# Experts as fp32 matmuls in four 32-column tiles, fed from a ring of 14 weight units

## The diff under test

The expert matmuls take fp32 operands directly, with no splits of weights or tokens. An expert has 96 slots, three groups of 32. Each (column block of 256, slot group) pair is a job, and four jobs run in the four 32-column tiles of the array; twelve jobs make three rounds over the same weight units. A step has 1024 hidden columns (the fourth and last 512). The weights land in a ring of 14 units: the six raw buffers and eight units over the freed split buffers. All eight experts, not seven, now return their outputs through `y_sent`. There are up to two more passes under branches, where there was one.

```diff
-STEPS = D_E // 512
-CAPACITY = P
+STEPS = 4
+WIDE = 1024
+LANES = 32
+GROUPS = 3
+CAPACITY = GROUPS * LANES
+PASSES = -(-T // CAPACITY)
-PER_EXPERT = 6 * STEPS
+PER_EXPERT = 42
+RING = 14
...
+        def ring(k):
+            n = k % RING
+            if n < RAW:
+                return raw[:, (MOE_U + n) % RAW, :]
+            m = n - RAW
+            if m < 2 * SPLIT:
+                m = (MOE_U + m // 2) % SPLIT + SPLIT * (m % 2)
+            return deep[:, m, :]
...
+            def load_ring(k, src, i, half):
+                first = isinstance(i, int) and i == 0
+                if not first or half or k >= RING:
+                    sp.wait_ge(ring_used, i * PER_EXPERT + (MOE_UNITS * half + k - RING + 1))
+                elif k < RAW:
+                    sp.wait_ge(lo_ready, MOE_U + k - RAW + 1)
+                else:
+                    sp.wait_ge(unit_used, MOE_U - SPLIT + min((k - RAW) // 2 + 1, SPLIT))
+                sp.dma_start(ring(k).rearrange("p (a b) -> p a b", a=src.shape[1]), src).then_inc(ring_landed[k % RING], 16)
+            def store_y(e, n):
+                sp.wait_ge(y_added, e * 3 + (3 * n + 4))
+                for d in range(4):
+                    for g in range(GROUPS):
+                        t, r = job(d, g)
+                        sp.dma_start(y_sent[bass.ds(e * CAPACITY + LANES * g, LANES), 256 * d:256 * d + 256],
+                                     y_e[LANES * t:LANES * t + LANES, y_at[r]:y_at[r] + 256]).then_inc(y_stored, 16)
...
+                def hidden(i, j):
...
+                    V.tensor_tensor(e_hid[:, 0:width], e_silu[:, 0:width], flat[:, UP:UP + width], ALU.mult).then_inc(e_hid_ready, 1)
+                def add_y(i, n):
...
+                        V.tensor_tensor(y_e[:, :], y_e[:, :], part, ALU.add).then_inc(y_added, 1)
...
-                expert(EXPERTS - 1, True)
-                add()
-                dve.wait_ge(h_added, half + 1)
+                dve.wait_ge(y_back_landed, 64 * (half + 1))
+                for t in range(TT):
+                    for n in range(2):
+                        combine(t, n)
...
-                            for hf in range(2):
-                                w = unit(pe, base + 6 * j + shift + 2 * k2 + hf, 4, i, PER_EXPERT)
-                                for k in range(4):
-                                    kk = 4 * hf + k
-                                    last = mm3(psum[:, k2, :], [a[:, kk, :] for a in (sel_hi, sel_lo)],
-                                               [a[:, k, :] for a in w], kk == 0, kk == KC - 1)
-                                last.then_inc(unit_used, 1)
+                def project(i, k, j, bank):
+                    units, a, width = (4, 2, 256) if j < STEPS - 1 else (2, 4, P)
+                    for r in range(GROUPS):
+                        for hf in range(units):
+                            if r == 0:
+                                landed_at(i, k + hf)
+                            w = ring(k + hf).rearrange("p (a b) -> p a b", a=a)
+                            for c in range(a):
+                                kk = a * hf + c
+                                for t in range(4):
+                                    block, g = (4 * r + t) // GROUPS, (4 * r + t) % GROUPS
+                                    last = M.matmul(flat[LANES * t:LANES * t + LANES, bank + width * r:bank + width * r + width],
+                                                    sel[:, kk, LANES * g:LANES * g + LANES], w[:, c, width * block:width * block + width],
+                                                    start=kk == 0, stop=kk == KC - 1)
+                            if r == GROUPS - 1:
+                                last.then_inc(ring_used, 1)
...
+                def down(i, k, j, r, start=True, stop=True):
...
+                            for t in range(4):
+                                d, g = (4 * r + t) // GROUPS, (4 * r + t) % GROUPS
+                                t_in, r_in = job(block, g)
+                                last = M.matmul(flat[LANES * t:LANES * t + LANES, DOWN + y_at[r]:DOWN + y_at[r] + 256],
+                                                eT[:, j, r_in * per + cc, LANES * t_in:LANES * t_in + LANES], w[:, c, 256 * d:256 * d + 256],
+                                                start=start and cf == 0, stop=stop and cf == (7 if j < STEPS - 1 else 3))
...
+                def expert(i):
...
+                    gate(i, 0, 0)
+                    up(i, 4, 0)
+                    gate(i, 8, 1)
+                    turn(i, 0)
+                    up(i, 12, 1)
+                    down_all(i, 16, 0)
...
+            for half in range(1, PASSES):
+                with pe.If(pe.value_load(most_i[0:1, 0:1], min_val=0, max_val=T) > CAPACITY * half):
+                    expert_pass(half)
```

More of the change, by code:

```diff
@@ L101, in hybrid_trunk, with fb, mb @@
         psum = ctx.enter_context(nc.psum_tensor("psum", [P, 8, 512], F32))
+        sb("to_line", [P, 16])
+        with ExitStack() as split:
+            def fb(name, shape, dt=F32R):
+                return split.enter_context(nc.sbuf_tensor(name, shape, dt))
+            w_hi = fb("w_hi", [P, SPLIT, UNIT])
+            w_lo = fb("w_lo", [P, SPLIT, UNIT])
+            fb("quarter_line", [P, 8], F32)
+            xT_hi = fb("xT_hi", [P, KC, T])
+            xT_lo = fb("xT_lo", [P, KC, T])
+            fb("rest_line", [P, 8], F32)
+            with ExitStack() as own:
+                def mb(name, shape, dt=F32):
+                    return own.enter_context(nc.sbuf_tensor(name, shape, dt))
+                gates = mb("gates", [P, 24, T])
+                tok = mb("tok", [P, TT, PT_N])
+                sbT = mb("sbT", [P, 4, T])
+                uv = mb("uv", [P, TT, 512])
+                qT = mb("qT", [P, 2, T])
+                kT = mb("kT", [P, 4, T])
+                att = mb("att", [P, HEADS, 384])
+                y_hi = mb("y_hi", [P, 3, 2, T], F32R)
+                y_lo = mb("y_lo", [P, 3, 2, T], F32R)
+                sgu_T = mb("sgu_T", [P, 4, P])
+                sgu_g = mb("sgu_g", [P, T])
+                small = mb("small", [P, 256])
+                posT = mb("posT", [P, 64])
+                biasT = mb("biasT", [P, LAYERS, 4])
+                w2k = mb("w2k", [P, 2, P])
+                w2v = mb("w2v", [P, 2, HD])
+                hid_cT = mb("hid_cT", [P, 2, 2, CMP_M])
+                kcT = mb("kcT", [P, CMP_M])
+                vc = mb("vc", [CMP_M, HD])
+                fold = mb("fold", [P, CMP_M])
+                pc = mb("pc", [P, 2, TT, 2, CMP_M])
+            with ExitStack() as own:
+                def mb(name, shape, dt=F32):
+                    return own.enter_context(nc.sbuf_tensor(name, shape, dt))
+                mb("ffn_to_line", [P, 16])
+                f_silu = mb("f_silu", [P, 512])
+                f_hid = mb("f_hid", [P, 512])
+                f_hi = mb("f_hi", [P, 2, 2, T], F32R)
+                f_lo = mb("f_lo", [P, 2, 2, T], F32R)
+                nought = mb("nought", [P, D])
         with ExitStack() as own:
@@ L117, in hybrid_trunk @@
[L117 to L142, removed]
+            deep = mb("deep", [P, RING - RAW, UNIT])
+            pick = mb("pick", [P, TT, CAPACITY])
             x_rows = mb("x_rows", [P, D])
             y_back = mb("y_back", [P, TT, 2, D])
[L145 to L151, removed]
+            sel = mb("sel", [P, KC, CAPACITY])
@@ L225, in hybrid_trunk @@
             sem("slots_ready"), sem("x_stored"), sem("x_rows_landed"), sem("y_stored"), sem("y_back_zero"), sem("y_back_landed"), sem("h_combined"))
[L226 to L231, removed]
+        gather_done, sel_ready = sem("gather_done"), sem("sel_ready")
+        ring_landed = [sem(f"ring_landed{n}") for n in range(RING)]
+        ring_used = sem("ring_used")
+        e_silu_ready, e_hid_ready, e_T, eT_ready, y_added, rest_step = (
+            sem("e_silu_ready"), sem("e_hid_ready"), sem("e_T"), sem("eT_ready"), sem("y_added"), sem("rest_step"))
         two_merged = sem("two_merged")
@@ L288, in hybrid_trunk, with job @@
         xT = (xT_hi, xT_lo)
+        def ring(k):
[6 more added lines that the diff above has]
+            return deep[:, m, :]
+        def job(block, group):
+            q = GROUPS * block + group
+            return q % 4, q // 4
+        gate_end, up_end = (4, 12, 24, 34), (8, 16, 28, 36)
+        flat = psum[:, :, :].rearrange("p b c -> p (b c)")
+        GATE, UP, DOWN, TURN = 0, 1024, 2048, 3072
+        y_at = (0, 512, 256)
+        down_end = (20, 32, 42)
         block = ctx.enter_context(nc.Block())
@@ L341, in expert_units @@
                           for w in (moe_w_gate, moe_w_up))
-                def down(e, j, u, k):
-                    for hf in range(2):
[L345 to L353, removed]
-                    if j:
[L355 to L371, removed]
@@ L372, in _ @@
-            expert_stream(0, MOE_U)
+                k = 0
+                for j in range(STEPS + 1):
```

(249 more changed lines are left out.)

174 lines of the change are left out of this document (51 added, 123 removed).

## The computation

```python
logits = (h @ router_w).astype(jnp.float32)
top_val, top_idx = lax.top_k(logits, TOP_K)          # TOP_K = 2 of 8 experts
wts = jax.nn.softmax(top_val, axis=-1)
gate = jnp.sum(jax.nn.one_hot(top_idx, N_EXPERTS) * wts[..., None], axis=-2)
a = jnp.einsum('nd,edf->nef', xc, w_gate)            # (8, 1024, 3584)
u = jnp.einsum('nd,edf->nef', xc, w_up)              # (8, 1024, 3584)
hid = jax.nn.silu(a) * u * gc[..., None]
y = jnp.einsum('nef,efd->nd', hid, w_down)           # (8, 3584, 1024)
```

## Where the time went without the edit

| | before |
|---|---|
| median of 3 runs | 1594.34 us (1591.11 to 1594.74) |
| profiled execution | 1594.88 us, span 1593.2 us |
| PE busy | 1542.9 us (97%), 8572 matmuls |
| DVE busy | 1181.8 us (74%) |
| ACT busy | 1023.5 us (64%) |
| PEclk | 0.98 before 630 us, 1.00 in the expert stage |
| transfers | 472.59 MB, mean 297 GB/s |
| chain that ended last | PE 89%, DVE 5%, ACT 3% |

### Its profile

The page is one execution under the profiler, slowest core; times in us unless marked ns, Lnnn a source line. Parts: engine busy times, 40 slices in busy tenths (PEclk is TensorE's granted clock), DMA queues, the critical chain, the costliest instruction groups (busy, mean ns, idle before and its releaser), DMA issues.

```text
span 1593.2 us, 22155 instructions
## 1 busy us (share of the span) xinstructions
PE 1542.9 (97%) x8572; PEld 1324.2 (83%) x8572; DVE 1181.8 (74%) x816; ACT 1023.5 (64%) x809; POOL 91.2 (6%) x104
## 2 busy tenths in 40 slices
PE   7999999999999999999999999999999999999995
PEld 6989789999899977887887887887887887887884
DVE  4555755454564666888888888888888888888895
ACT  4655553343575654777777777777777777777773
POOL 2110310000110032000000000000000000000200
PEclk9999999999999998999999999999999999999998
DMA  9664476545755355999999999999999999999992
GB/s 335 210 225 133 134 250 204 192 158 165 252 171 192 117 172 204 376 388 358 391 380 357 393 381 352 388 384 350 394 380 351 391 384 349 392 386 345 397 395 85
DMA packets 222196, 472.59 MB, mean 297 GB/s; under 512 B 7773, under 2 KB 61045, under 8 KB 222128
## 3 DMA queue, kind: packets, MB, share of 16 engines
q1 hardware_dynamic: 215408, 447.61, 77.4%
q0 software_dynamic: 6720, 24.06, 4.3%
HBM read 460.91 MB, written 11.01 MB: 296 GB/s over the span
## 4 chain that ended last, share of the span: by engine, by line
PE 89%; DVE 5%; ACT 3%; issue 1%; POOL 1%; DMA 0%; DVEq 0%; ACTq 0%; POOLq 0%
PE psum L271 28%; PE psum L273 28%; PE psum L272 27%; DVE w_lo L261 3%; PE psum L1601 2%; ACT w_hi L254 1%; POOL gates L467 1%; DVE hn L819 1%; ACT y_e L747 1%; PE psum L1303 0%; DMA gain<-in_norm_g 0%; PE psum L1541 0%; DVE xT_lo L827 0%; PE psum L1352 0%; ACT eT_hi L769 0%
## 5 line engine op out<-in xcount | busy, mean ns | idle before, releaser
L261 DVE TENSOR_TENSOR w_lo<-raw,w_hi 128x2048 fp32r<-128x2048 f32 (+1 forms) x424 | 965.1, 2283 | 238.4 <-ACT w_hi L254 237.2
L254 ACT ACTIVATE w_hi<-raw 128x2048 fp32r<-128x2048 f32 (+1 forms) x424 | 807.1, 1906 | 274.4 <-PE psum L273 262.4
L271 PE MATMUL psum<-w_hi,sel_hi 128*128 128x512 f32 x896 | 356.7, 398 | 9.4 <-DVE w_lo L261 7.1
L273 PE MATMUL psum<-w_hi,sel_lo 128*128 128x512 f32 x896 | 350.2, 391 | 0.0
L272 PE MATMUL psum<-w_lo,sel_hi 128*128 128x512 f32 x896 | 349.6, 390 | 0.0
L271 PE MATMUL psum<-xT_hi,w_hi 128*128 128x256 f32 (+1 forms) x800 | 227.1, 284 | 8.5 <-DVE xT_lo L827 8.5
L272 PE MATMUL psum<-xT_lo,w_hi 128*128 128x256 f32 (+1 forms) x800 | 224.8, 281 | 0.0
L273 PE MATMUL psum<-xT_hi,w_lo 128*128 128x256 f32 (+1 forms) x800 | 224.7, 281 | 0.0
L271 PEld LDWEIGHTS psum<-w_hi,sel_hi 128*128 128x128 f32 x896 | 168.6, 188 | 49.0 <-DVE w_lo L261 12.2
L273 PEld LDWEIGHTS psum<-w_hi,sel_lo 128*128 128x128 f32 x896 | 168.5, 188 | 36.2
L272 PEld LDWEIGHTS psum<-w_lo,sel_hi 128*128 128x128 f32 x896 | 168.9, 189 | 33.3
(11 more groups left out here) (281 smaller groups left out, 1325.8 us busy)
## 6 DMA issues: line engine op xcount, KB each, us to landing
raw<-in_moe_w_gate SPq DMA_DIRECT2D x112, 1024.0 KB, 7.0
raw<-in_moe_w_up SPq DMA_DIRECT2D x112, 1024.0 KB, 6.9
raw<-in_moe_w_down SPq DMA_DIRECT2D x112, 1024.0 KB, 7.1
raw<-in_w_in SPq DMA_DIRECT2D x36, 1024.0 KB, 6.2
raw<-in_ffn_w_gate SPq DMA_DIRECT2D x10, 1024.0 KB, 5.5
raw<-in_ffn_w_up SPq DMA_DIRECT2D x10, 1024.0 KB, 5.6
raw<-in_ffn_w_down SPq DMA_DIRECT2D x10, 1024.0 KB, 4.9
gates<-in_cmp_w POOLq DMA_DIRECT2D x4, 2048.0 KB, 12.8
```

Source lines behind the costliest of these rows:

```text
L254: nc.scalar.activation(w_hi[0:parts, u % SPLIT, 0:n], raw[0:parts, u % RAW, 0:n], ACT.Copy).then_inc(hi_ready, 1)
L261: nc.vector.tensor_tensor(w_lo[0:parts, u % SPLIT, 0:n], raw[0:parts, u % RAW, 0:n], w_hi[0:parts, u % SPLIT, 0:n].bitcast(F32), ALU.subtr ...
L271: nc.tensor.matmul(o, lhs[0], rhs[0], start=start, stop=False)
L273: return nc.tensor.matmul(o, lhs[1], rhs[0], start=False, stop=stop)
```

## Forecast, written ahead of the run

TensorE and the transfers were taken to bound the expert stage, both running full. From 1594 us, 54 us were gained there and 14 us added at the end: 1594 - 54 + 14 = 1554 us, range 1515 to 1615.

## Measured

The kernel now needs 4.2% more time.

The changed kernel takes 1662.12 us (median of 4 runs, 1656.62 to 1663.02) against 1594.54 us: a ratio of 1.042 with a 95% interval of 1.0392 to 1.0448. It is 4% slower where 2.5% faster was forecast. The profiled execution took 1656.62 us, span 1654.8 us.

The account below looks back on a forecast made before the run.

Parts of the forecast that it names:

- The tiled matmul records: Expert stage, TensorE: 48 records a weight unit at about 0.053 us each, 2.56 us a unit, 860 us for 336 units.
- The 0.213 us: Expert stage, TensorE: the time whose quarter was taken as about 0.053 us a record, four tiled records running at a time.
- TensorE was to want about 910 us: Expert stage: 860 us of records plus some 50 us of transposes and tiled/whole-array changes, instead of 964 us; gain about 54 us.
- slow case: Expert stage: records sustain only 0.058 us, weight loads or code loading stall each; 2.9 us a unit, about 1650 us.
- The transfers were to suffice: Expert stage: weights at 388 to 403 GB/s, 2.6 to 2.7 us a unit, about 860 us after the start, just enough.
- The last expert's way through memory: Kernel end: twelve stores, four indirect gathers, four combines and a second branch test were to add 14 us.
- The gathers: Kernel end, GpSimd: four indirect gathers of about 2.3 us, counted within the 14 us more.
- The branch tests: Kernel end: a second branch test was to be added, where one had taken 4 us; counted within the 14 us more.

## Looking back

### Why the prediction was wrong

The forecast was 1554 us, 40 us faster; the change cost 68 us. The main cause is that TensorE stands still for its own instructions. In the changed kernel's profile it idles 40 us at the seven jumps of its expert loop and 28 us in the 128-column steps, waiting for no engine and no weights that the profile shows; each of these 21 gaps ends 1.2 to 2.0 us after a 16 KB packet of instructions has landed. It loses 2.3 to 3.1 us more after each jump at a lower clock, 20 us in all. With the loop written out and three quarters of the weight traffic of experts 1 to 7 left out (the output is then another), the same matmuls have no such gap and the kernel takes 1564.5 us instead of 1662.1 us. The gaps and the lower clock, 88 us, are most of these 97.6 us.

Point by point:

- The tiled matmul records, of which four run at a time, were to cost about 0.053 us, 2.56 us a weight unit. This held: 192 records take 10.36 us, 0.054 us each and 2.59 us a unit, wherever no gap or lower clock comes in. The 0.213 us of which 0.053 is a quarter is in no row; in the trace four tiled records start within 0.02 us, and the fours 0.216 us apart.
- TensorE was to want about 910 us for the expert stage. This held as a demand: with no gaps an expert takes 113.4 us, and the stage took 909.6 us. It failed as a duration: the stage of the changed kernel took 1007.7 us, where it had been 964.4 us. The step that failed is the one from TensorE's work to the stage's time, since nothing in the sum was for the supply of instructions. It also took every unit as 24 matmuls of 256 columns; four units of each expert are 48 of 128 columns, the same work for TensorE in twice the code. The forecast named code loading only as a part of its slow case.
- The transfers were to suffice. This held at the pace that was reached. In dense stretches they moved 399 to 408 GB/s, and they stood nearly still at the end of each expert because the ring was full. TensorE was not seen to wait for weights, nor with the loop written out, at 119.1 us an expert. At 113.4 us no kernel ran with all its weights; it would want 388 GB/s (an estimate: 42 units of 1.05 MB in that time).
- The last expert's way through memory was to cost 14 us more at the end. The mechanism was right, the size was 19.6 us. Twelve stores are issued over 8.2 us and the first gather starts 11.9 us after the first store, a wait to which the forecast gave no figure; to the combines it is 9.6 us more, and these take 5.1 us. The gathers themselves cost GpSimd 1.0 us each, not 2.3. The branch tests cost less than thought: 2.0 us from the last combine to the next work, where it was 3.6 us before.
- The slow case was that the records sustain only 0.058 us and weight or code loading stalls each, 2.9 us a unit and about 1650 us, beyond its own range, which ended at 1615 us. By the forecast's own terms it gives 1668 us: 336 x 2.9 + 50 = 1024 us is 60 us over 964, and 14 come on top. Both figures lie near the measured 1662 us by luck: the records kept their rate, and the loss lies in a few long gaps.

What sets the gaps can be read from the blocks. In the narrow step with dense transfers (406 GB/s, DMA share 1.03) the starts after two gaps lie 6.2 us and 128 records, so 256 instructions, apart: a block comes in 6.2 us, and the instruction packets of that step start 6.0 to 6.3 us apart. A step of 256-column matmuls uses one in 6.9 us (128 x 0.054), so its code just keeps up. A step of 128-column matmuls uses one in 3.45 us and must wait. With a quarter of the weight loads (a DMA share of 0.30 to 0.37 in this step) the packets came as little as 3.3 to 3.6 us apart, and the step ran without a gap. At a jump the packet that ends the gap starts 2.7 to 3.6 us after TensorE's last matmul began, and with the quarter loads 1.1 to 1.5 us after it; the gaps are 5.3 to 6.1 us and 3.6 to 3.9 us. The quarter loads alone gave 1602.2 us in one run, writing the loop out alone 1607.0 us.

The Trainium skill has this under "Runtime: NRT & Kernel Launch", section "Instruction fetch mechanics": code comes in 16 KiB blocks of 256 instructions through a DMA queue, TensorE's instruction memory has room for 2048 instructions, and a taken branch whose target is outside the current window of two blocks forces a load of the target's block before execution goes on. The traces agree on the blocks and on the load at the jump: 184 packets for 3.01 MB, gaps 256 instructions apart, and gaps at the jump. They differ on the window. The kernel before had a loop too, over experts 1 to 6, but its body is 42 units x 12 matmuls, about 1,080 instructions with weight loads and transposes. That is over four blocks, and yet its instruction queue moved no packet between 831 and 1461 us, in five turns of the loop: what is held is more than two blocks. Between 700 and 1500 us it moved 7 packets, where the changed kernel, with over 4,400 in the body, moves 120; and TensorE's waits in those 800 us, for split weights, were 0.9 us at most.

### What to carry to other kernels

When a change multiplies the matmul instructions, set the time in which an engine uses 256 of them against the time in which 256 arrive under the kernel's own transfer load (here 6.2 us), and watch small matmuls above all. Count the body of a loop: one that grows past what the engine holds is loaded anew at each turn (here 1,080 instructions were not, over 4,400 were), and writing out such a loop gave 55 us of 1662. The packets of the instruction queue in the stage before and after tell this at a glance.

### What the runs showed of the hardware

- The four 32-column tiles ran at once over 17,664 records, 14,592 of them of 256 columns: 0.054 us a record of these, where one lasts 0.379 us from start to end.
- Weight traffic slows the code of an engine: with it the narrow step waits 4.0 us an expert for two blocks, with a quarter of each load, or in the last expert with none left, not at all. An expert takes 126.5 us; it is 7.4 us less without jumps, 7.7 us less with light traffic and 13.1 us less with both.
- After 6.05 us without a matmul the granted clock was 0.51 over 737.9 to 744.1 us, the lower of its two levels (1.2 GHz instead of 2.4), and 576 records took 34.22 us instead of 31.08. After gaps of 1.5 and 2.5 us close together it was 0.72 over 712 to 718 us in the first expert; after the same gaps in the second it stayed at 1.00 (841.9 to 845.4 us).
- The loads of the deep ring start before the router is done: its small weights landed 6.1 us after their issue, at a DMA share of 1.03, where it had been 2.9 us at 0.67, and TensorE waited 2.6 us for them. That the traffic is the reason was not tried by itself.
- What was not tried: whether the depth of the queue of waiting weight loads or only their rate slows the code.
